# Eight bank slots for query and key tiles, x scaled in two parts, and the last weight table kept in SBUF

**Profiler page.** One profiled execution on the slowest core, in us unless ns is written; L12 is line 12 of the kernel. 1 busy time (PEld: TensorE's weight loads), 2 busy tenths in 40 slices (PEclk: granted clock), 3 DMA queues, 4 the chain that ended last, 5 costly groups with the idle time before them and its releaser, 6 DMA issues. The chain is left out here.

```text
span 3376.3 us, 44805 instructions
## 1 busy us (share of the span) xinstructions
PE 3223.0 (95%) x15268; PEld 2753.7 (82%) x15268; DVE 2039.0 (60%) x2980; ACT 1319.1 (39%) x2029; POOL 1371.8 (41%) x686
## 2 busy tenths in 40 slices
PE   6999889999999999999998899999989897999999
PEld 4888668888888888888876677999989896888887
DVE  5562386613653164411157668987957766888887
ACT  3222243323332233322244653244857652333333
POOL 3444335444544444444443224466423343222221
PEclk8999989999999999999999889999999998999999
DMA  6554325532654222222322003355888899999997
GB/s 251 195 189 144 106 88 205 195 110 81 216 191 145 95 89 99 94 93 95 106 81 75 25 32 113 102 172 172 293 322 306 291 349 363 342 361 361 366 358 273
DMA packets 237531, 636.91 MB, mean 189 GB/s; under 512 B 22880, under 2 KB 105056, under 8 KB 233824
## 3 DMA queue, kind: packets, MB, share of 16 engines
q1 hardware_dynamic: 89440, 324.78, 27.5%
q10 hardware_dynamic: 111104, 176.30, 14.8%
q0 software_dynamic: 36864, 134.23, 11.2%
HBM read 580.69 MB, written 54.53 MB: 188 GB/s over the span
## 5 line engine op out<-in xcount | busy, mean ns | idle before, releaser
L532 POOL TENSOR_TENSOR wlo<-raw,whi 128x1024 fp32r<-128x1024 f32 x394 | 1022.4, 2598 | 1233.3 <-ACT whi L575 1232.7
L1765 PE MATMUL bank<-hhi,whi 128*128 128x512 f32 (+1 forms) x2688 | 1005.8, 374 | 51.4 <-DVE hlo L1328 22.1
L1766 PE MATMUL bank<-hlo,whi 128*128 128x512 f32 (+1 forms) x2688 | 997.2, 371 | 0.0
L1767 PE MATMUL bank<-hhi,wlo 128*128 128x512 f32 (+1 forms) x2688 | 996.6, 371 | 0.0
L575 ACT ACTIVATE whi<-raw 128x1024 fp32r<-128x1024 f32 x599 | 631.9, 1058 | 911.2 <-PE bank L1767 532.9
L1765 PEld LDWEIGHTS bank<-hhi,whi 128*128 128x128 f32 x2688 | 510.0, 190 | 123.8 <-issue 23.9
L1767 PEld LDWEIGHTS bank<-hhi,wlo 128*128 128x128 f32 x2688 | 509.4, 190 | 66.8
L1766 PEld LDWEIGHTS bank<-hlo,whi 128*128 128x128 f32 x2688 | 510.0, 190 | 66.1 <-issue 0.7
L1064 DVE CUSTOM_DVE_ANT_0 ada_raw<-ada_raw,cond_row 128x1024 f32<-128x1024 f32 x128 | 307.3, 2432 | 156.9 <-DMA ada_raw<-ada_dram 156.8
L1601 DVE TENSOR_TENSOR wlo<-raw,whi 128x1024 fp32r<-128x1024 f32 x205 | 250.7, 1223 | 161.8 <-ACT whi L575 140.2
L2183 PE MATMUL bank<-whi,we 128*128 128x512 f32 x768 | 300.4, 391 | 9.4 <-DVE we L1727 6.1
(11 more groups left out here) (326 smaller groups left out, 4063.6 us busy)
## 6 DMA issues: line engine op xcount, KB each, us to landing
raw<-stream_dram SPq DMA_DIRECT2D x599, 512.0 KB
ada_raw<-ada_dram ACTq DMA_DIRECT2D x128, 512.0 KB, 4.1
expert_acts<-act_out ACTq DMA_DIRECT2D x128, 192.0 KB
expert_weights<-spread ACTq DMA_DIRECT2D x24, 1024.0 KB
g_ring<-expert_weights ACTq DMA_DIRECT2D x128, 192.0 KB
act_in<-expert_acts ACTq DMA_DIRECT2D x128, 192.0 KB
first_raw<-ada_dram SPq DMA_DIRECT2D x8, 1024.0 KB, 18.1
x<-xin_dram ACTq DMA_DIRECT2D x1, 2048.0 KB, 7.1
```

The source lines that it names most:

```text
L532: pool.tensor_tensor(wlo[:, s, :, :], raw[:, s, :, :], whi[:, s, :, :].bitcast(F32), ALU.subtract).then_inc(lo_ready, 1)
L1765: pe.matmul(bank, whi[:, s, b, :], rhi, start=start, stop=False)
L1766: pe.matmul(bank, whi[:, s, b, :], rlo, start=False, stop=False)
L1767: return pe.matmul(bank, wlo[:, s, b, :], rhi, start=False, stop=stop)
```

**Starting point.**

| | before |
|---|---|
| time, median of 3 | 3367.31 us (3367.08 to 3372.91) |
| the profiled execution's own time | 3378.14 us |
| its span | 3376.3 us |
| mean granted TensorE clock | 0.973 |
| TensorE busy | 3223.0 us (95%) |
| VectorE busy | 2039.0 us (60%) |
| ScalarE busy | 1319.1 us (39%) |
| GpSimd busy | 1371.8 us (41%) |
| HBM read, written | 580.69 MB, 54.53 MB |
| stores `expert_weights<-spread` | 24 of 1024 KB |
| loads `g_ring<-expert_weights` | 128 of 192 KB |

**Task.**

```python
def second_block(x, ...):
    h = rms_norm_2(x, norm_mix)
    proj = h @ w_in                      # q | k | v | x_rg | g_rg, 512 each
    qh = rms_norm_2(to_heads(q), q_norm)
    kh = rms_norm_2(to_heads(k), k_norm)
    o_sb = stick_breaking_attention(qh, kh, to_heads(v))
    x_rg = causal_depthwise_conv(x_rg, conv_w, conv_b)
    o_rg = rg_lru(x_rg, rg_w_a, rg_b_a, rg_w_x, rg_b_x, rg_lambda)
    o_rg = o_rg * gelu(g_rg)
    mixed = concatenate([rms_norm_2(o_sb, ...), rms_norm_2(o_rg, ...)])
    x = x + mixed @ w_out
    h = rms_norm_2(x, norm_ffn)
    return x + peer_ffn(h, ...)

def peer_ffn(x, w_query, sub_keys, expert_u, expert_v):
    # 8 heads x 16 chosen of 128 x 128 experts for each token
    s = scores of the queries against sub_keys
    idx, g = top 16 pairs for each head, softmax of their scores
    act = gelu(einsum('td,thkd->thk', x, expert_u[idx]))
    return einsum('thk,thkd->td', g * act, expert_v[idx])
```

**Patch.** QK_BANK gets a bank for each of the eight query and key tiles, and the banks of xr, gr and the gates are moved accordingly; TensorE's wait for `qn` in the qk segment goes. The scaling of x by the final norm is taken off VectorE: GpSimd multiplies x by the norm's reciprocal, between its `lo` steps from segment gr on, and the feature gain is applied at the residual addition after attention. The reciprocal itself moves up ahead of the query norms. ScalarE's wait for `rg_done` before copying v goes. In the expert part the third table stays in SBUF: it is neither stored nor reloaded, and VectorE's product per column is two instructions, one of 256 columns from the reloaded tables and one of 128 from `spread`. `we`, `x_back` and `y` lie elsewhere, and x is reloaded after the last up column in place of beside the stores.

```diff
--- before.py
+++ after.py
@@ -97,9 +97,9 @@
 N_SMALL2 = _at
 
 HEADS = 8
-QK_BANK = (4, 5, 2, 3)
-XR_BANK = (0, 1, 4, 5)
-GR_BANK = (2, 3, 6, 7)
+QK_BANK = (4, 5, 2, 3, 4, 5, 0, 1)
+XR_BANK = (2, 3, 4, 5)
+GR_BANK = (0, 1, 6, 7)
 CT = 4
 N_PLAIN = 5
 BLK, MASK, MEAN_H, IDENT, IOTA = range(N_PLAIN)
@@ -298,17 +298,17 @@
     ring = place("ring", 48, [P, RING, D], F32)
     spread = place("spread", 100, [P, NK, P], F32)
 
-    g_ring = place("g_ring", 177, [P, 4, TD], F32)
+    g_ring = place("g_ring", 177, [P, 4, TD - P], F32)
     act_out = place("act_out", 164, [P, 4, TD], F32)
-    act_in = place("act_in", 183, [P, 4, TD], F32)
-    we32 = place("we32", 189, [P, 2, TD], F32)
-
-    we = place("we", 100, [P, WSLOTS, 2, TD], F32R)
-    x_back = place("x_back", 116, [P, KT, T], F32)
-    y = place("y", 132, [P, TT, D], F32)
-
-
-    expert_weights = nc.dram_tensor("expert_weights", (DT, P, NK, P), F32).ap()
+    act_in = place("act_in", 181, [P, 4, TD], F32)
+    we32 = place("we32", 187, [P, 2, TD], F32)
+
+    we = [place(f"we{s}", at_kb, [P, 2, TD], F32R) for s, at_kb in enumerate((190, 193, 196, 172))]
+    x_back = place("x_back", 64, [P, KT, T], F32)
+    y = place("y", 80, [P, TT, D], F32)
+
+
+    expert_weights = nc.dram_tensor("expert_weights", (DT - 1, P, NK, P), F32).ap()
 
     expert_acts = nc.dram_tensor("expert_acts", (NK, P, TD), F32).ap()
     x_kept = nc.dram_tensor("x_kept", (P, KT, T), F32).ap()
@@ -433,7 +433,6 @@
     hot_used = sem("hot_used")
     spread_ready = sem("spread_ready")
     spilled = sem("spilled")
-    spilled_late = sem("spilled_late")
     acts_stored = [sem(f"acts_stored{s}") for s in range(4)]
     a_landed = [sem(f"a_landed{s}") for s in range(4)]
     g_landed = [sem(f"g_landed{s}") for s in range(4)]
@@ -541,7 +540,12 @@
                     lo(c, None, 0)
 
 
-            lo_range(0, SEG["mix_out"][0] + LOOK)
+            lo_range(0, SEG["gr"][0])
+            pool.wait_ge(rstd_ready, ALL_NORMS.index(7) + 1)
+            for k in range(KT):
+                lo(SEG["gr"][0] + k, None, 0)
+                pool.tensor_tensor(x[:, k, :], x[:, k, :], final_std[:, :], ALU.mult).then_inc(x_ready, 1)
+            lo_range(SEG["gr"][0] + KT, SEG["mix_out"][0] + LOOK)
             for u, (h, i) in enumerate(UNITS):
                 n = T - P * i
                 pool.wait_ge(w32_ready, u + 1)
@@ -781,7 +785,7 @@
                     act.wait_ge(qms_ready, t - 1)
                 else:
                     act.wait_ge(pair_scaled, 2 * DEFERRED.index(7) + t + 1)
-                act.activation(qsq[:, t % 2, :], psum[QK_BANK[t % 4]][:, :] if t >= 2 else q_scaled[:, t, :], ACT.Square).then_inc(qsq_ready, 1)
+                act.activation(qsq[:, t % 2, :], psum[QK_BANK[t]][:, :] if t >= 2 else q_scaled[:, t, :], ACT.Square).then_inc(qsq_ready, 1)
                 if t:
                     q_std(t - 1)
                 if t >= 2:
@@ -817,7 +821,7 @@
                     act.wait_ge(gate_products, c + 1)
                 else:
                     act.wait_ge(pe_groups, SEG["gates"][0] + 1)
-                b = 4 * (c % 2)
+                b = 2 + 2 * (c % 2)
                 act.activation(r_gate[:, c, :], psum[b][:, :], ACT.Sigmoid, bias=S2("b_a", c)).then_inc(gates_ready, 1)
                 act.activation(i_gate[:, c, :], psum[b + 1][:, :], ACT.Sigmoid, bias=S2("b_x", c)).then_inc(gates_ready, 1)
                 act.wait_ge(gates_ready, 2 * c + 2)
@@ -834,7 +838,6 @@
                 hi(g0 + c + LOOK)
             act.wait_ge(pe_groups, g0 + CT)
             act.wait_ge(q_ready, 2 * CT)
-            act.wait_ge(rg_done, CT)
             for c in range(CT):
                 act.activation(v_hi[:, c, :], psum[c][:, :], ACT.Copy).then_inc(vhi_ready, 1)
 
@@ -987,15 +990,10 @@
                 take_rows(CHUNKS * j + CHUNKS - 1)
                 act.wait_ge(spread_ready, 2 * CHUNKS * (j + 1))
                 for k in range(GAPS[j] - 4 * (j == DT - 1)):
-                    pieces = (k,) if j == DT - 1 else (2 * k, 2 * k + 1)
-                    for p in pieces:
-                        if p < PIECES:
+                    for p in (2 * k, 2 * k + 1):
+                        if j < DT - 1 and p < PIECES:
                             rows = slice(PIECE * p, PIECE * p + PIECE)
-                            act.dma_start(expert_weights[j][:, rows, :], spread[:, rows, :]).then_inc(
-                                spilled if j < DT - 1 or p < PIECES // 2 else spilled_late, 16)
-                    if j == DT - 1 and k == PIECES:
-                        act.wait_ge(spilled, 16 * PIECES * (DT - 1) + 16 * PIECES // 2)
-                        act.dma_start(x_back[:, :, :], x_kept).then_inc(x_landed, 16)
+                            act.dma_start(expert_weights[j][:, rows, :], spread[:, rows, :]).then_inc(spilled, 16)
                     column(CHUNK_AT[j] + CHUNKS + k, None)
 
             down = SEG["down"][0]
@@ -1010,7 +1008,7 @@
                 else:
                     g = expert_weights[:, :, bass.ds(i * 4 + m, 1), :].rearrange("a n m t -> n a (m t)")
                     a = expert_acts[bass.ds(i * 4 + m, 1)].rearrange("a n t -> (a n) t")
-                act.dma_start(g_ring[:, s, :].rearrange("p (a t) -> p a t", a=DT), g).then_inc(g_landed[s], 16)
+                act.dma_start(g_ring[:, s, :].rearrange("p (a t) -> p a t", a=DT - 1), g).then_inc(g_landed[s], 16)
                 act.dma_start(act_in[:, s, :], a).then_inc(a_landed[s], 16)
 
             def out_step(m, i=None):
@@ -1022,7 +1020,7 @@
                 act.wait_ge(we_mul, at(m + 1, i, 4))
                 if m >= WSLOTS:
                     act.wait_ge(pe_groups, at(down + m - WSLOTS + 1, i, 4))
-                act.activation(we[:, m % WSLOTS, 0, :], we32[:, m % 2, :], ACT.Copy).then_inc(we_hi_ready, 1)
+                act.activation(we[m % WSLOTS][:, 0, :], we32[:, m % 2, :], ACT.Copy).then_inc(we_hi_ready, 1)
 
             for k in range(4):
                 act.wait_ge(acts_stored[k], 16 * 3)
@@ -1032,10 +1030,10 @@
                 column(NK - 4 + k, None)
                 if k:
                     out_step(k - 1)
+            act.dma_start(x_back[:, :, :], x_kept).then_inc(x_landed, 16)
             store_acts(NK - 1, None)
             act.wait_ge(ring_used, PICKS)
             act.activation(gel[:, :], dots[:, :], ACT.Gelu_apprx_tanh).then_inc(gel_ready, 1)
-            act.wait_ge(spilled_late, 16 * PIECES // 2)
             for k in range(4):
                 act.wait_ge(acts_stored[k], 16 * NK // 4)
             for m in range(3, 8):
@@ -1404,6 +1402,8 @@
             norm_rest(7, rooted=True)
             scale_pair(7, (q_scaled[:, 0, :], q_scaled[:, 1, :]), (4, 5), SEG["qk"][0] + 2)
             dve.wait_ge(pair_scaled, 2 * DEFERRED.index(7) + 2)
+            dve.wait_ge(std_ready, ALL_NORMS.index(7) + 1)
+            dve.reciprocal(final_std[:, :], final_std[:, :]).then_inc(rstd_ready, 1)
             dve.memset(xpad[:, :, 0:8], 0.0).then_inc(setup_done, 1)
 
             def q_low(t):
@@ -1420,7 +1420,7 @@
                 if t >= 2:
                     dve.wait_ge(q_ready, t - 1)
                 gain = dk(5)[:, 0:1] if t < CT else S2("k_gain")
-                dve.scalar_tensor_tensor(qn[:, t % 2, :], psum[QK_BANK[t % 4]][:, :] if t >= 2 else q_scaled[:, t, :], gain, qrstd[:, :], ALU.mult, ALU.mult).then_inc(qn_ready, 1)
+                dve.scalar_tensor_tensor(qn[:, t % 2, :], psum[QK_BANK[t]][:, :] if t >= 2 else q_scaled[:, t, :], gain, qrstd[:, :], ALU.mult, ALU.mult).then_inc(qn_ready, 1)
                 if t:
                     q_low(t - 1)
             q_low(2 * CT - 1)
@@ -1443,13 +1443,6 @@
                 dve.wait_ge(xc_ready, c + 1)
                 dve.wait_ge(xc_hi_ready, c + 1)
                 dve.tensor_tensor(xc_lo[:, c, :], xc[:, c, :], xc_hi[:, c, :].bitcast(F32), ALU.subtract).then_inc(xc_lo_ready, 1)
-
-            dve.wait_ge(std_ready, ALL_NORMS.index(7) + 1)
-            dve.reciprocal(final_std[:, :], final_std[:, :]).then_inc(rstd_ready, 1)
-            dve.wait_ge(rstd_ready, ALL_NORMS.index(7) + 1)
-            for k in range(KT):
-                dve.scalar_tensor_tensor(x[:, k, :], x[:, k, :], S("final_g", k), final_std[:, :], ALU.mult, ALU.mult).then_inc(x_ready, 1)
-            dve.wait_ge(x_ready, 7 * KT)
 
             for c in range(CT):
                 dve.wait_ge(gates_ready, 2 * c + 2)
@@ -1529,14 +1522,14 @@
                 dve.wait_ge(mix_step, 3 * g + 4)
                 dve.tensor_tensor(out_part[:, 0, :], out_part[:, 0, :], out_part[:, 1, :], ALU.add).then_inc(mix_step, 1)
                 dve.wait_ge(mix_step, 3 * g + 5)
-                dve.tensor_tensor(x[:, g, :], out_part[:, 0, :], x[:, g, :], ALU.add).then_inc(x_ready, 1)
+                dve.scalar_tensor_tensor(x[:, g, :], x[:, g, :], S("final_g", g), out_part[:, 0, :], ALU.mult, ALU.add).then_inc(x_ready, 1)
                 add_square(10, g)
                 scaled_low(10, g)
```

(27 more changed lines are left out.)

**Predicted.** The prediction took TensorE as the limit almost everywhere, with time to regain only before attention and at the end of up: 3367 - 13 - 20 = 3334 us, plus 2 us for a late x, 3336 us, between 3322 and 3354.

**Outcome.**

| | before | changed |
|---|---|---|
| time, median of 7 | 3372.91 us (3367.08 to 3375.52) | 3355.98 us (3353.01 to 3362.35) |
| the profiled execution's own time | 3378.14 us | 3353.01 us |
| TensorE busy in it | 3223.0 us | 3213.2 us |
| HBM read, written | 580.69, 54.53 MB | 572.30, 46.14 MB |

The account below looks back on a forecast made before the run.

Parts of the forecast that it names:

- the projections ahead of attention: Before attention: TensorE's 11.1 us wait for qn and VectorE's waits for roots shrink; counted as 13 us saved.
- the end of the up segment: Last 120 us of up, DMA engines full at 385 GB/s: about 8.9 MB fewer transfers; counted as 20 us saved.
- nothing for down: Down stage: TensorE is busy for all of 400 us and never waits, so smaller loads are worth nothing.
- a late x: After the last up column: x, reloaded later, might arrive late; 2 us added to the time.
- The step that failed: End of up: the later reload of x stays hidden behind four groups of products if it lands in 16 us.
- The 23 us of transfers removed: End of up: eight 1 MB stores and a third of the first gate reloads go, about 8.9 MB at 385 GB/s.
- 14.3 us: Before attention: of VectorE's 22.7 us root waits, all but the first 8.4 us go; its chain moves up by up to this.
- The scaling of x: Before attention: taking these 12.8 us off VectorE gives little by itself, as it then still waits 1.6 us for ScalarE's a_dec.
- the 0.15 us that had been estimated: Down stage: extra VectorE time per column for the split product, leaving 0.6 us of slack in each 4.1 us column.
- The case put against the forecast: Down stage: split product costs VectorE over 0.9 us a column and paces it; 36 us more, 3370 us; slower given 0.05.

Follow-up runs that it names:

- Projections alone: The changed kernel with its expert part put back to that of the kernel before, leaving only the changes ahead of attention: 3360.62 us, ratio 0.9961.

**Why the forecast was right on the way and too large.**

The forecast took 13 us off for the projections ahead of attention, 20 us for the end of the up segment, nothing for down, and added 2 us for a late x: 31 us less. The kernel took 17 us less. By the stages of the two traces of the changed kernel, the projections gave 8 to 10 us of the 13 us, and the end of the kernel, from the last 16 up columns on, 8 to 9 us of the 18 us (the 20 us less the 2 us for a late x).

**The main cause of the outcome.** The change has two halves that each save time, and a fault that gives much of the second back. Projections alone: 12.2 us less (3372.8 to 3360.6 us). Keeping the third weight table in SBUF saves 15 us: with its eight stores put back, in a kernel without the fault, the time rose from 3344.1 to 3359.2 us. The fault: the 2 MB reload of x was issued just ahead of the store of the last column's activations, in one queue. ScalarE must see that store landed before it rounds the next weights. Its wait for it rose from 5.35 to 11.7 us, and TensorE idled 11.1 us behind `we`, against 6.1 us before. With the two DMA issues exchanged and nothing else changed, the kernel took 3344.1 us instead of 3356.1 us (ratio to the kernel before 0.9910, interval 0.9897 to 0.9923).

**The step that failed** is the sentence that the reload of x "starts later, hidden behind four groups of products if it lands in 16 us", with only 2 us added for a late x. It did land in 11.0 us, and TensorE never waited for it. Only its reader was asked about, not what stood behind it in the queue. The 2 us were put on the wrong wait, and the right one cost 8 to 9 us in the traces (of which some 3 us are time at half clock and may be chance) and 12 us in the medians. By the Trainium skill (DMA: Bandwidth & Descriptors, Queues, rings and completion order), each DMA engine takes the descriptors of one issuing engine's ring in order; the exchange of the two issues agrees, 11.7 us against 4.3 us.

**The end of up was otherwise sized well.** The 23 us of transfers removed were counted as 20 us on the path. The stores gave 15.1 us in the medians; with store and reload in the right order the tail was 17 us shorter than before (633.4 to 616.2 us).

**The projections: right in kind, too large in the traces.** Eight bank slots and the earlier reciprocal were to move VectorE's chain up by 14.3 us, and its convolution did start 14.4 us earlier. On the way to attention part was lost, so that this stage took 8 to 11 us less in five traces with the full change of the projections, where 13 us were forecast; the medians, with 12.2 us less and an interval of 8 to 18 us, leave room for the 13 us. In the first trace three places can be read, which together make 6.5 us, the difference between 14.4 and 7.9 us. The convolution got slower by 3.7 us: in each of its four steps one product took 1.67 instead of 0.75 us beside GpSimd's new product of x, and with that product cut down the gates started 3.7 us earlier. Then 1.2 us went as ScalarE waited for TensorE at the gates, whose weights came late through the same chain and whose first products ran at half clock (one every 0.43 us in place of one every 0.23 us). Another 1.6 us went as ScalarE waited for the first group of v, which ran partly at half clock too. TensorE had idled 3.2 us ahead of the gates and 2.1 us ahead of v; before the change only the second of these was there, and both ran at full clock. The forecast looked at what leaves VectorE, and not at what GpSimd does to VectorE when the work arrives there. The Trainium skill (SBUF — State Buffer, Who interferes with whom) has it that a VectorE instruction with two SBUF inputs contends with a GpSimd instruction that reads SBUF, and that the ports they share are an exclusive lock; the slow products, which have two such inputs, end some 0.6 us after GpSimd's, so the trace agrees.

**The scaling of x** on VectorE (12.8 us) was rightly given almost nothing: ScalarE's results came too late for VectorE to use the free time, which turned into waits of 10.2 and 7.4 us.

**Down** was right too. TensorE stayed busy for all of 400 us, the smaller loads (347 instead of 361 GB/s) bought nothing, and the split product cost VectorE 0.08 us a column, under the 0.15 us that had been estimated without a row for it. The case put against the forecast, a down stage paced by VectorE at over 0.9 us more a column, was far off.

**What to carry to other kernels.**

When a transfer is moved, ask two questions: when does its reader need it, and which transfer now stands behind it in the queue, with who waiting. A large load that nobody is in a hurry for belongs behind the small store that everybody waits for. When work moves to GpSimd, look at which VectorE products with two SBUF inputs run beside it and whether they are on the path; and compare stages, cut at the same instructions, before a difference between two single traces is explained.

**What the runs showed of the hardware.**

The length of attention varied from 95.0 to 106.8 us over seven traces, and between 97.2 and 106.8 us in two executions of the same program. TensorE was granted half its clock (1.2 instead of 2.4 GHz) for parts of that stretch in every trace, after it had idled 12.1 us ahead of attention, with means over 110 us of 0.85 and 0.75 in those two. A single trace can thus carry nearly 10 us of gain or loss in this stage that is not the kernel's.

From the last 16 up columns to the end, the seven traces took 616.2 to 633.4 us. Take away TensorE's idle time (14.0 to 26.6 us) and half of the time in which it was busy at half clock (9.7 to 18.3 us), and 597.3 to 598.1 us are left in all seven. So the time at half clock has to be counted beside the idle time when such a stage is compared, and it did not follow the idle time: 22.1 us idle came with 9.7 us busy at half clock in one trace, and 18.4 us idle with 17.0 us in another.

A load of 2 MB from DRAM and a store of 192 KB issued 0.4 us behind it in one queue landed within 2 us of one another, the store 12 us after its issue.
